# Spreading the samples' queries with GpSimd copies, and loading cache pages over 128 partitions

### What is the reference?

```python
def latent_scores(q_lat, q_rope, c, kr):
    s = jnp.einsum('bqhc,bkc->bhqk', q_lat, c, preferred_element_type=jnp.float32)
    s = s + jnp.einsum('bqhr,bkr->bhqk', q_rope, kr, preferred_element_type=jnp.float32)
    return s * SM_SCALE
...
    s_past = latent_scores(q_lat, q_rope, past_c, past_kr)
    s_new = latent_scores(q_lat, q_rope, c, kr)
...
    p = jax.nn.softmax(jnp.concatenate([s_past, s_new], axis=-1), axis=-1).astype(c.dtype)
    return (jnp.einsum('bhqk,bkc->bqhc', p[..., :P], past_c)
            + jnp.einsum('bhqk,bkc->bqhc', p[..., P:], c))
...
    past_c = cache_kv_latent[page_table].reshape(DB, past_len, KV_LORA)
    past_kr = cache_k_rope[page_table].reshape(DB, past_len, QK_ROPE)
```

### What was edited?

The 18 DMAs of ScalarE's queue become 18 copies on GpSimd (stage_queries), in four rounds of four copies and two rope copies. The first sample's new-key product reads its rope queries from QRS rather than from Q4. A page load now fills all 128 partitions with one key each (2 KB of latents, 256 B of ropes), where it filled 32 partitions with four keys each (8 KB and 1 KB); the number of loads stays at 16 a unit. Ropes have semaphores of their own and are turned once a unit. The table has room for two samples and is loaded two samples ahead. SyncE's loop over the samples is written out. VectorE's new_top comes before finish.

```diff
-        Q4_LOADS = 18
+        Q4_PARTS = 18
...
-        table = sb("table", [1, PAGES], I32)
+        table = sb("table", [1, 2 * PAGES], I32)
...
-            def load_latents(u, s, pages):
-
-                dst = half_pages(u, s).rearrange("p (a c) -> p a c", a=1)
-                for q in range(4):
-                    sp.dma_start(dst[32 * q:32 * q + 32],
-                                 io["cache_kv_latent"].rearrange("n (p k) c -> p n (k c)", k=4)[:, bass.ds(pages[q], 1)])\
-                        .then_inc(half_landed(u, s)[0], 16)
...
+            def pages_of(u):
+
+                i = u // 2
+                if u % 2 == 0:
+                    sp.wait_ge(table_in[i % 2], 16 * (i // 2 + 1))
+                    sp.wait_ge(ones_set, 1)
+                at = u % 4 * 8
+                pages = [sp.value_load(table[0:1, at + n:at + n + 1], min_val=0,
+                                       max_val=io["cache_kv_latent"].shape[0] - 1) for n in range(8)]
+                if u % 2 and i + 2 < NS:
+                    load_table(i + 2)
+                return pages
+
+            def load_latents(u, pages):
+
+                for n in range(8):
+                    dst = half_pages(u, n // 4).rearrange("p (a c) -> p a c", a=1)[:, :, n % 4 * CL:(n % 4 + 1) * CL]
+                    sp.dma_start(dst, io["cache_kv_latent"].rearrange("n p c -> p n c")[:, bass.ds(pages[n], 1)])\
+                        .then_inc(half_landed(u, n // 4)[0], 16)
+
+            def load_ropes(u, pages):
+
+                for n in range(8):
+                    dst = unit_ropes(u).rearrange("p (a c) -> p a c", a=1)[:, :, n * DR:(n + 1) * DR]
+                    sp.dma_start(dst, io["cache_k_rope"].rearrange("n p c -> p n c")[:, bass.ds(pages[n], 1)])\
+                        .then_inc(ropes_landed(u)[0], 16)
...
-            with sp.Fori(1, NS // 2) as i:
-                for e in range(2):
-                    pages_of(bass.ds(2 * i + e, 1))
-                    for k in (2 * e, 2 * e + 1):
-                        pages = [page(8 * (k % 2) + q) for q in range(8)]
-                        sp.wait_ge(unit_read, 4 * i + k - 3)
-                        sp.wait_ge(ones_set, 1)
-                        for s in range(2):
-                            load_latents(k, s, pages[4 * s:4 * s + 4])
-                            load_ropes(k, s, pages[4 * s:4 * s + 4])
+            for u in range(4, UNITS2):
+                pages = pages_of(u)
+                sp.wait_ge(ones_set, 1)
+                sp.wait_ge(unit_read, u - 3)
+                load_latents(u, pages)
+                load_ropes(u, pages)
...
-            def queries(i):
-
-                dst = Q4[1 if i else 0]
-                for m in range(4):
-                    for a in range(4):
-                        act.dma_start(dst[32 * a:32 * a + 32, 4 * m:4 * m + 4], QLAT[32 * m:32 * m + 32, i]).then_inc(q4_in, 16)
-                for r in range(2):
-                    act.dma_start(dst[:, 16 + r], QRS[r][:, 64 * i:64 * i + 64]).then_inc(q4_in, 16)
...
+            def stage_queries(i):
+
+                dst = Q4[1 if i else 0]
+                for d in range(4):
+                    for m in range(4):
+                        a = (m + d) % 4
+                        nc.gpsimd.tensor_copy(dst[32 * a:32 * a + 32, 4 * m:4 * m + 4], QLAT[32 * m:32 * m + 32, i])\
+                            .then_inc(q4_staged, 1)
+                    pool.wait_ge(q4_staged, Q4_PARTS * i + 4 * d + 4)
+                for r in range(2):
+                    nc.gpsimd.tensor_copy(dst[:, 16 + r], QRS[r][:, 64 * i:64 * i + 64]).then_inc(q4_staged, 1)
+
             pool.wait_ge(ql_used, NH)
             pool.wait_ge(qrs_c, 2)
+            stage_queries(0)
+            pool.wait_ge(q4_staged, Q4_PARTS)
+            pool.sem_inc(q4_set, 1)
+            pool.wait_ge(s_mm, 4 * NH)
+            stage_queries(1)
+            pool.wait_ge(pv_mm, NH)
             for i in range(1, NS):
...
-                pool.wait_ge(q4_in, 16 * Q4_LOADS * (i + 1))
+                pool.wait_ge(q4_staged, Q4_PARTS * (i + 1))
                 pool.wait_ge(score_mm, 2 * i)
                 nc.gpsimd.tensor_copy(Q4[0], Q4[1]).then_inc(q4_set, 1)
+                if i < NS - 1:
+                    pool.wait_ge(q4_set, i + 1)
+                    stage_queries(i + 1)
...
-                    turn_ropes(u + 3, 0)
-                    turn_ropes(u + 3, 1)
+                    turn_ropes(u + 3)
+                    new_top(i + 1)
                 finish(i)
-                if more:
-                    new_top(i + 1)
...
-            pe.wait_ge(q4_in, 16 * Q4_LOADS)
-            new_keys([QLAT[:, 0, c, :] for c in range(4)] + [Q4[0][:, 16 + r, :] for r in range(2)])
+            new_keys([QLAT[:, 0, c, :] for c in range(4)] + [QRS[r][:, 0:64] for r in range(2)])
```

More of the change, by code:

```diff
@@ L431, in decoder_step @@
         UNITS2 = 2 * NS
-        CHUNKS = 4
+        CHUNKS = 3
         OUTS = 3
         MERGES = 5
-        Q4_LOADS = 18
+        Q4_PARTS = 18
         UNIT_PAGES = 8 * CL
@@ L446, in half_pages, with unit_ropes @@
             return HELD[:, a:a + 4 * CL]
-        def half_ropes(u, s):
-            return ROPES[u % 4][:, 256 * s:256 * s + 256]
+        def unit_ropes(u):
+            return ROPES[u % 4]
         kvt_done, kvt_used, key_halves = sem("kvt_done"), sem("kvt_used"), sem("key_halves")
@@ L457, in decoder_step @@
         pt_mm, pt_used, pv_mm = sem("pt_mm"), sem("pt_used"), sem("pv_mm")
-        table_in, keys_turned, score_mm, unit_read, q4_in, csn_mm = (
-            sem("table_in"), sem("keys_turned"), sem("score_mm"), sem("unit_read"), sem("q4_in"), sem("csn_mm"))
+        table_in, keys_turned, score_mm, unit_read, q4_staged, csn_mm = (
+            [sem(f"table_in{e}") for e in range(2)], sem("keys_turned"), sem("score_mm"), sem("unit_read"), sem("q4_staged"),
+            sem("csn_mm"))
+        ropes_in = [sem(f"ropes_in{k}") for k in range(4)]
         pages_in = [[sem(f"pages_in{k}{h}") for h in range(2)] for k in range(4)]
@@ L471, in decoder_step, with ropes_landed @@
                                                                   sem("y_turned"), sem("y_copied_v"), sem("y_copied_a"))
-        table = sb("table", [1, PAGES], I32)
+        table = sb("table", [1, 2 * PAGES], I32)
         block = ctx.enter_context(nc.Block())
         def half_landed(u, s):
-            return pages_in[u % 4][s], 128 * (u // 4 + 1)
+            return pages_in[u % 4][s], 64 * (u // 4 + 1)
+        def ropes_landed(u):
+            return ropes_in[u % 4], 128 * (u // 4 + 1)
@@ L500, in load_ropes, with load_table @@
[L500 to L508, removed]
+            def load_table(i):
+                sp.dma_start(table[0:1, i % 2 * PAGES:(i % 2 + 1) * PAGES], io["page_table"][i:i + 1, :])                    .then_inc(table_in[i % 2], 16)
@@ L509, in cache_loads @@
+            load_table(0)
+            load_table(1)
             sp.wait_ge(ones_set, 1)
@@ L511, in cache_loads @@
             sp.wait_ge(pe_read_raw, 3)
-            pages = [page(q) for q in range(16)]
-            for s in range(2):
-                load_latents(0, s, pages[4 * s:4 * s + 4])
+            pages = pages_of(0)
+            load_latents(0, pages)
             sp.wait_ge(kvt_done, NH)
             sp.wait_ge(v_mm, NH // 2)
[L517 to L525, removed]
+            load_ropes(0, pages)
+            pages = pages_of(1)
+            load_latents(1, pages)
+            load_ropes(1, pages)
+            pages = pages_of(2)
+            load_latents(2, pages)
+            late = pages_of(3)
+            sp.wait_ge(ones_set, 1)
             sp.wait_ge(pe_read_raw, 4)
-            for s in range(2):
-                load_latents(3, s, pages[8 + 4 * s:12 + 4 * s])
+            load_latents(3, late)
             sp.wait_ge(s_mm, 4 * NH)
-            for s in range(2):
-                load_ropes(2, s, pages[4 * s:4 * s + 4])
+            load_ropes(2, pages)
             sp.wait_ge(pv_mm, NH)
-            for s in range(2):
-                load_ropes(3, s, pages[8 + 4 * s:12 + 4 * s])
-            with sp.Fori(1, NS // 2) as i:
-                for e in range(2):
-                    pages_of(bass.ds(2 * i + e, 1))
-                    for k in (2 * e, 2 * e + 1):
-                        pages = [page(8 * (k % 2) + q) for q in range(8)]
-                        sp.wait_ge(unit_read, 4 * i + k - 3)
-                        sp.wait_ge(ones_set, 1)
-                        for s in range(2):
-                            load_latents(k, s, pages[4 * s:4 * s + 4])
-                            load_ropes(k, s, pages[4 * s:4 * s + 4])
+            load_ropes(3, late)
+            for u in range(4, UNITS2):
+                pages = pages_of(u)
+                sp.wait_ge(ones_set, 1)
+                sp.wait_ge(unit_read, u - 3)
+                load_latents(u, pages)
+                load_ropes(u, pages)
         @block.sync
@@ L1411, in _ @@
```

(25 more changed lines are left out.)

### What does the profiler show before the change?

The page is one execution under the profiler, slowest core; times in us unless marked ns, Lnnn a source line. Parts: engine busy times, 40 slices in busy tenths (PEclk is TensorE's granted clock), DMA queues, the critical chain, the costliest instruction groups (busy, mean ns, idle before and its releaser), DMA issues.

```text
span 1850.2 us, 39735 instructions
## 1 busy us (share of the span) xinstructions
PE 1683.0 (91%) x15818; PEld 1562.7 (84%) x15818; DVE 927.8 (50%) x2134; ACT 681.9 (37%) x1296; POOL 980.1 (53%) x823
## 2 busy tenths in 40 slices
PE   7998899999999999999998388578999999999998
PEld 6997799988999999989766255355989999999988
DVE  5897799844224556662655354544162222222283
ACT  5565444453454544532232011102242222322342
POOL 4994799966899966744110000000645455554652
PEclk9998999999999999999999789778999999999999
DMA  7322355543445532223004557865612322222201
GB/s 211 102 81 61 128 171 171 160 140 124 141 157 182 160 114 77 70 52 122 1 1 103 128 119 166 176 147 130 204 44 86 91 91 91 68 78 81 92 24 52
DMA packets 167835, 203.43 MB, mean 110 GB/s; under 512 B 21034, under 2 KB 134276, under 8 KB 163603
## 3 DMA queue, kind: packets, MB, share of 16 engines
q1 hardware_dynamic: 155150, 194.28, 36.5%
q10 hardware_dynamic: 12548, 7.41, 1.7%
HBM read 192.14 MB, written 4.79 MB: 106 GB/s over the span
## 4 chain that ended last, share of the span: by engine, by line
PE 63%; POOL 11%; DVE 9%; SPq 6%; issue 5%; DMA 3%; ACT 2%; ACTq 1%; POOLq 0%; DVEq 0%
PE bank L2557 19%; PE bank L2559 18%; PE bank L2558 18%; POOL WL L1509 4%; SPq L490 2%; SPq L504 2%; SPq L496 2%; POOL WL L1507 2%; POOL acc L1534 1%; POOL R L1572 1%; PE bank L3063 1%; PE bank L3092 1%; POOL root L1572 1%; DMA table<-in_page_table 1%; DVE bank L1807 1%
## 5 line engine op out<-in xcount | busy, mean ns | idle before, releaser
L1509 POOL TENSOR_TENSOR WL<-RAW,WH 128x1024 fp32r<-128x1024 f32 (+3 forms) x279 | 575.0, 2069 | 256.8 <-ACT WH L825 255.1
L2557 PE MATMUL bank<-AH,WH 128*128 128x288 f32 x2080 | 626.6, 301 | 30.1 <-DVE AL L1779 13.4
L2558 PE MATMUL bank<-AL,WH 128*128 128x288 f32 x2080 | 617.4, 297 | 0.0
L2559 PE MATMUL bank<-AH,WL 128*128 128x288 f32 x2080 | 617.2, 297 | 0.0
L2557 PEld LDWEIGHTS bank<-AH,WH 128*128 128x128 f32 x2080 | 394.7, 190 | 41.6 <-DVE AL L1779 16.1
L2558 PEld LDWEIGHTS bank<-AL,WH 128*128 128x128 f32 x2080 | 395.2, 190 | 0.7
L2559 PEld LDWEIGHTS bank<-AH,WL 128*128 128x128 f32 x2080 | 395.0, 190 | 0.0
L825 ACT ACTIVATE WH<-RAW 128x1024 fp32r<-128x1024 f32 (+1 forms) x281 | 291.9, 1045 | 264.6 <-PE bank L2559 264.2
L2557 PE MATMUL bank<-BH,WH 128*128 128x288 f32 (+1 forms) x1120 | 337.0, 301 | 13.8 <-DVE S L1828 4.1
L2559 PE MATMUL bank<-BH,WL 128*128 128x288 f32 (+1 forms) x1120 | 333.5, 298 | 0.0
L2558 PE MATMUL bank<-BL,WH 128*128 128x288 f32 (+1 forms) x1120 | 333.4, 298 | 0.0
(11 more groups left out here) (308 smaller groups left out, 2076.6 us busy)
## 6 DMA issues: line engine op xcount, KB each, us to landing
RAW<-in_w_up SPq DMA_DIRECT2D x48, 1024.0 KB, 5.5
RAW<-in_w_down SPq DMA_DIRECT2D x48, 1024.0 KB, 5.2
HELD<-in_cache_kv_latent SPq DMA_DIRECT2D x128, 256.0 KB, 5.3
RAW<-in_conv_pw SPq DMA_DIRECT2D x16, 512.0 KB, 7.2
RAW<-in_conv_pw SPq DMA_DIRECT2D x8, 1024.0 KB, 5.2
RAW<-in_ple_gate SPq DMA_DIRECT2D x8, 1024.0 KB, 5.2
S<-S ACTq DMA_DIRECT2D x136, 32.0 KB
RAW<-in_w_o SPq DMA_DIRECT2D x4, 1024.0 KB, 7.5
```

The lines of the kernel that those rows point to most:

```text
L1509: nc.gpsimd.tensor_tensor(dst, src, hi, ALU.subtract).then_inc(lo_done, 1)
L2557: nc.tensor.matmul(out, wh, xh, start=first, stop=False)
L2558: nc.tensor.matmul(out, wh, xl, start=False, stop=False)
L2559: return nc.tensor.matmul(out, wl, xh, start=False, stop=last)
```

### How fast was the old version?

| | us |
|---|---|
| median of 3 runs (1844.89 to 1852.63) | 1846.39 |
| the profiled execution, its own time | 1851.93 |
| its span in the trace | 1850.2 |
| TensorE / VectorE / ScalarE / GpSimd busy | 1683.0 / 927.8 / 681.9 / 980.1 |
| samples' stage: first scores start | 1053.90 |
| samples' stage: scores of the last sample start | 1274.87 |
| TensorE busy in 1235 to 1270 | 24.55 of 35.00, granted clock 0.79 |
| DMA engines busy in 1045 to 1082, 1082 to 1125, 1235 to 1270 | 17%, 83%, 74% |
| four cache loads issued by SyncE | 1.82 |

### What did the forecast say?

SyncE was taken to still pace the later samples, at 25 to 26 us each. Savings of 20 us at the head and 6 us by 7 samples (42 us) made 62 us: 1846 - 62 = 1784 us, range 1762 to 1816 us.

### Faster or slower?

Run time went down by 2.7%.

The changed kernel takes 1797.51 us (median of 4 runs, 1795.42 to 1799.78) against 1847.08 us for the kernel before, timed beside it: a ratio of 0.9727, 95% interval 0.9702 to 0.9753, or 49.6 us less. The profiled execution took 1795.42 us, 2.1 us under its median; that of before took 1851.93 us, 4.9 us over the 1847.08 us. So the spans of the two traces stand 56.6 us apart, of which about 7 us are this scatter.

A forecast was written before the change was run, and what follows sets the result against it.

The forecast's parts named there:

- The head: Before the first sample's new-key product: TensorE's 24.33 us wait for query DMAs goes, GpSimd copying in about 8 us; 20 us saved.
- The pace: Later samples of the sampled attention: SyncE still paces, at 25 to 26 us a sample, 42 us saved.
- the factor of 7: Sampled attention: the saving of 6 us a sample was counted for 7 samples, 42 us.
- the issue pitch: SyncE's page loads: a 128-partition issue has a pitch of 0.45 us, no more than now; 32 issues counted at 0.5 us.
- TensorE's own chain: TensorE's work in each sample of the sampled attention, without its wait: 22 to 23 us.
- ScalarE's late exponential: Each sample: 18 issues leave ScalarE's merge exponential 11.15 us late, and TensorE stands 4.59 us before its scores.
- The table: SyncE in the later samples: a page-table round trip of 5.05 us for each sample goes.
- 8 us a sample: SyncE in the later samples: table round trip (5.05 us each) and loop's end (6.17 us for every two) both go.
- The strongest rival, small packets: Sampled attention: 256 B rope packets bind the DMA engines, 36 us a sample, 1858 us in all; slower given 0.03.
- The other fear: Sampled attention: GpSimd's copies slow VectorE's transposes; no size or chance of its own given.
- The loop's end: SyncE's loop over the later samples: 6.17 us at its end for every two samples goes.

### Why the prediction held in its sum, and where its steps missed

**The outcome.** The change takes 49.6 us off 1847.1 us. Forecast were 1784 us, range 1762 to 1816 us. The main cause, shown by runs, is in two parts. The head of the stage waited 24.33 us for the query DMAs. And SyncE, which reads page numbers and issues the cache loads, paced the samples behind the first: in one sample of two it stood 4.7 to 5.7 us for the page table behind its own loads, in the other 5.8 to 6.2 us at the loop's end and 1.4 to 1.6 us for the table. Built up on the kernel before, each with its ratio to that kernel: query copies on GpSimd in place of the DMAs alone 0.989, 21 us; the loop written out as well 0.985, 7 us more; the rest of the change 0.973, 22 us more. The third part is the wait for the table, for with the table read per sample and the old page shapes put back into the changed kernel the ratio was 0.985 again.

**The head: right.** The prediction counted 20 us, because TensorE stood 24.33 us for the query DMAs before the new-key product, and because some 8 us of copies on an idle GpSimd would take their place. The 16 latent copies took 7.4 us and the two rope copies 0.7 us, and with them alone the first scores came 21.7 us forward. One thing was not seen: half of that wait hung on the cache loads beside the queries, since with the query DMAs kept and only the loads changed it was 12.08 us.

**The pace: right engine, too large a gain.** The prediction let SyncE pace at 25 to 26 us a sample and counted 6 us by 7 samples, 42 us. In the two traces it was 33.9 us. The step that missed most is the factor of 7. The step from the first sample's scores to the second's fell only from 31.3 to 30.2 us: in it SyncE waits 9.3 us for TensorE's first products with the pages to free a buffer, and only from there on does its own time set the pace. The other six went from 31.6 to 26.1 us each, 32.8 us together, close to the 6 us forecast for each. The rest is the issue pitch. The prediction took that of wide loads from two of the prompt's loads at the start, 0.45 us, but those name no page in a register; the wide page loads ran at 0.52 us and the narrow ones at 0.50 us. A sample cost SyncE 26.4 to 26.9 us in the middle of the stage, where 25 us were counted. Against the medians, where the change is worth 49.6 us, the forecast of 62 us was 12 us too large; the two traces, 56.6 us apart, hold about 7 us of scatter. That SyncE paces is shown: with the page numbers written into the program and as many bytes moved, the kernel took 1760.6 us, and the six steps took 20.0 us each.

**TensorE's own chain: wrong.** It was put at 22 to 23 us without its wait. It is 20.0 us, seen in the kernel with written-in page numbers, where nothing held it and the granted clock was 1.00. While TensorE waits in each sample, the changed kernel's granted clock is 0.90 over the late samples, so part of its "busy" time there is the lower of the two levels, 1.2 in place of 2.4 GHz. This did not touch the sum, since SyncE paced.

**ScalarE's late exponential: right, but worth little on the way.** With 18 issues in its queue ScalarE ran the merge exponential 11 us late and held up a sample's second scores on TensorE by over 4 us. Taking that away from the kernel before moved the pace only from 31.6 to 31.1 us: SyncE was behind it. With the loads changed and ScalarE's issues kept the pace is 27.2 us; without them 26.7 us.

**The table: a price that hung on something else.** The prediction charged the table 5.05 us for each sample, as if the wait were a fixed round trip. It is not fixed. In the changed kernel with the table read per sample the wait was 5.0 to 5.5 us behind narrow loads and 1.2 to 2.1 us behind wide ones. The trace of before had the clue (its chain of waits):

```profile
1168.50 5.67 DMA table<-in_page_table
...
1206.67 1.35 DMA table<-in_page_table
```

The second comes right after a loop end, when SyncE had issued no load for 6 us. So the "8 us a sample" of the prediction, 5.05 us and half of 6.17 us, were 6.3 us in these two samples (6.17, 1.35 and 5.05 us); the sum did not use them. By the Trainium skill, "DMA: Bandwidth & Descriptors", section "Queues, rings and completion order", a DMA's semaphore increment is a strongly ordered write that lands only after every earlier write of that DMA engine. The measured waits agree: in the kernel where a rope load took 6.5 us to land, the table took 5.0 to 5.5 us, and in the one where it took 3.1 us, 1.2 to 2.1 us.

**The strongest rival, small packets: wrong side.** It feared that rope packets of 256 B, four times as many, would bind the DMA engines. The wide form was the cheaper one for the DMA engines: 56% busy at 178 GB/s against 81% at 181 GB/s for the narrow form. In time it made no difference by itself: with the narrow form put back the changed kernel took 1797.0 us. The other fear, that GpSimd's copies would slow VectorE's transposes, did not come true either: a transpose of 128x2048 takes 2.3 us before and after. The Trainium skill, "SBUF — State Buffer", section "Door 1: The DMA port swizzle", says that 32 neighbouring partitions reach 8 of the 16 DMA ports and 128 reach all; the two shares agree with that in direction. The Trainium skill, "DMA: Bandwidth & Descriptors", section "Specifications", wants 512 B or more for line rate; here packets of that small kind carried only a ninth of a page's bytes (256 B beside 2 KB) and did not show. That the ports are the cause was not isolated by a run.

**The loop's end.** SyncE stood for 5.5 to 6.2 us there before the next table load. With the loop written out the stand went, but of 11.1 us in the two only 6 to 8 us stayed gained, because the table wait behind each grew from 1.3 us to over 4 us. The Trainium skill, "Runtime: NRT & Kernel Launch", section "Instruction fetch mechanics", says that a taken branch to a target outside the instruction window has to fetch it by DMA first; that the stand went with the branch agrees, and what filled it was not tried.

**What did nothing.** These are the ropes' own semaphores, the latents issued ahead of the ropes, and the new place of the new-key maximum (new_top). With the old page shapes and the table read per sample put back into the changed kernel it took 1822.6 us, while the kernel before with query copies and a written-out loop took 1822.4 us. The ratios to the kernel before, 0.9845 and 0.9849, are known to about 5 us.

### What carries over to other kernels?

Where one queue both issues loads and waits for a small read that steers them, the small read pays for the whole backlog ahead of it: fetch it ahead, or make the backlog cheaper; having one, the other adds little (here 0 to 5 us of some 22 us). Undoing a single part tells nothing of its worth when a second part covers for it, so undo them together too. Count what the issuing engine does for each step (here 32 issues and 16 register loads, over 26 us) as a bound of its own beside bytes and matmuls, and count only the steps in which that engine is the one waited for. Removing a wait early in such a chain can be handed back by the next one, as the loop's end was by the table.

### What did the runs show of the hardware?

- A page load of 256 KB over 128 partitions and one over 32 partitions with the same bytes differ little in issue pitch (0.52 against 0.50 us), but the DMA engines are 56% against 81% busy at 178 and 181 GB/s.
- A 64-byte table read on SyncE's queue took 1.2 to 2.1 us behind wide loads, 4.3 to 5.7 us behind narrow ones, and 1.3 to 1.6 us behind narrow ones after SyncE had stood for some 6 us at a loop's end.
- A page number read from SBUF into a SyncE register costs 0.55 us of SyncE, and an issue of a wide load 0.52 us with its page in a register, 0.46 us with its page written in. Both together, 10.6 us a sample, were worth 37 us of the kernel when left out.
- In the first sample TensorE's scores stand several times for 1.4 to 1.9 us, and for 2.9 to 5.7 us once with query copies beside 32-partition loads, with nothing but issue shown; in later samples they do not. What fills these stands stays open.
